# A norm's broadcast row made from repeated scale columns instead of a diagonal, and fp32 products of constants in the waits of four residual norms

## The chip, the cores and the metric

The kernel runs on one core of a Trainium2 chip. The metric is the device time of one execution in microseconds (us). A time before is the median of three runs, and one execution was recorded by the profiler.

## The reference, cut to what matters

Two transformer blocks follow each other on x of 512 tokens by 1024 channels, in fp32. The first block has a gated mixer with a convolution branch and a feed-forward part. The second has two layers, one with attention and one with a pooling mixer, each followed by a gated feed-forward part. What matters here is the norm around each residual of the second block:

```
def rmsnorm_2(x, g):
    y = x * lax.rsqrt(jnp.mean(x * x, axis=-1, keepdims=True) + RMS_EPS)
    return y * g

for layer in range(2):
    g = norm_g[layer]
    u = rmsnorm_2(h, g[0])
    m = mixer(u)                          # attention, then pooling
    h = h + rmsnorm_2(m, g[1])            # residual norms r1, r3
    u = rmsnorm_2(h, g[2])
    h = h + rmsnorm_2(swiglu(u), g[3])    # residual norms r2, r4
```

## The kernel before

Everything is held transposed: channels on the 128 partitions in eight chunks (C = 8), the 512 tokens along the free dimension. Weights are split into a high and a low fp32r part (ScalarE copies, VectorE subtracts: `split_hi`, `split_lo`), and each 128x512 block of a product is 24 matmuls: eight chunks times high by high, low by high, high by low (`block`, L396 to L398). Each engine has its own hand-written program, and semaphores tie them together: an instruction waits until a semaphore has reached a count.

A norm needs, for each token, the inverse root of the mean of squares, and needs it as a 128x512 tile that holds this row on every partition. The steps are the same for all nine norms (n1, nb, na, n2, nf in the first block, r1 to r4 in the second):

- PE sums the squares over the partitions with one-column matmuls into bank 6 (`pe_sum_last`, L521 for the running sum ACC and L525 for the last square), which gives a 128x4 tile: token 128 i + p stands in row p, column i.
- VectorE makes the mean (`dve_mean`, L553), POOL raises it to the power -0.5 into STAT (`pool_rsqrt`, L587; semaphore n_rs).
- VectorE multiplies the identity by the four columns into a 128x512 tile DG of four diagonals (`diag`, L562; semaphore n_dg).
- PE multiplies a matrix of ones by DG (`pe_bcast`, L531), one fp32 matmul of 512 columns, which the profile shows as two records. Bank 7 (RB) now holds the row on all partitions.

For r1 and r3, x is renewed chunk by chunk (`dve_renew`): VectorE multiplies m by RB (L762) and adds to x (L764), ScalarE multiplies by the next gain into XG (L787) and into the high part (L788), and VectorE makes the low part (L779). The next stage begins with plain fp32 products of XG with raw weights (`pe_phase_renewed`, L467), two of 512 columns for each chunk, and goes on with split products (L396 on). Their scale is not yet known: the next norm's mean of squares follows from sums that don't need the renewed x, namely of x times m and of m times m (SXM and SMM), which PE sums over the partitions (`pe_sum_cross`, L543). `dve_next_mean` joins them (four small VectorE operations), POOL raises to the power, `diag` and `pe_bcast_next` (L549) broadcast it into bank 5. The products of the last chunk for these sums, x*m (L715), m*m into SMM (L721) and x*m into SXM (L724), are put under the power and under the broadcast of r1; r3 has them on lines of its own (L2610, L2614, L2617).

For r2 the renewed x goes to the pooling mixer: `pool_tokens` multiplies two chunks by a group's weights (L1666, 16 records a group), ScalarE scales the result by the next norm's scale (L1998), `pool_windows` multiplies by the window matrices (L1680), and ScalarE and VectorE make squares, m and cross sums of each of eight outputs. PE's order there is written out by hand: tokens of group 0, then for each group g tokens of g + 1 and windows of g. r3 follows. For r4 the chunks are added (L745, L741) and stored.

On PE, r1 and r3 run in the order sums, broadcast, cross sums, products of the renewed x. On VectorE the order is mean, last x*m product, diagonal, the two last cross sums, then for each chunk multiply and add; after chunk 2 the next mean, after chunk 4 the next diagonal, and low parts after chunks 3, 5 and 7 and at the end.

Of the kernel before, what the change touches and what calls it, by code (L numbers as in the profile page):

```python
# [16 lines left out]
ALU = mybir.AluOpType  # L17
ACT = mybir.ActivationFunctionType

P = 128  # L20
# [55 lines left out]
def build_program(nc, xT, vec, ada_w, w_in, w_out, ffi, ffo, ln_rows, ws, bs, att_w, att_out, bf, pe, w1, w2,  # L76
                  pool_w, f2i, f2o, outT):
    ctx = ExitStack()
    with ctx:
# [189 lines left out]
        n_dg = sem("norm_diagonal")  # L269
# [189 lines left out]
        def pe_phase_renewed(name, q):  # L459

            pe_, n, xg = nc.tensor, N0[name], C + C * (name == "ffi2")
            for t in range(2):
                pe_.wait_ge(ld[t], 16 * (ROUND[name] + 1))
            for k in range(C):
                pe_.wait_ge(n_xg, xg + k + 1)
                for t in range(2):
                    m = pe_.matmul(PS[2 + t][:, :], RAW[t][:, k * P:(k + 1) * P], XG[:, k, :], start=k == 0,  # L467
                                   stop=k == C - 1)
                    if k == C - 1:
                        m.then_inc(mm, 1)  # L470
                if k == 5:
                    pe_bcast_next(q)
            for t in (2, 3):
                pe_.wait_ge(ev[t % 2], O0[name] // 2)
                block(n + t, t % 2, C, HH, HL, 0, PS[t % 2], True, True, q.lo)
            with nc.tensor.Fori(1, G[name]) as g:
                for t in range(4):
                    pe_.wait_ge(ev[t % 2], O0[name] // 2 + 2 * g + t // 2)
                    block(n + 4 * g + t, t % 2, C, HH, HL, 0, PS[t % 2], True, True)
# [49 lines left out]
        def pe_bcast(nj_, bank=None):  # L529
            nc.tensor.wait_ge(n_dg, nj_.turn)  # L530
            nc.tensor.matmul((RB if bank is None else bank)[:, :], ONE[:, :], DG, start=True, stop=True).then_inc(n_rb, 1)  # L531
# [15 lines left out]
        def pe_bcast_next(nj_):  # L547
            nc.tensor.wait_ge(n_dg, nj_.turn)
            nc.tensor.matmul(RB2[:, :], ONE[:, :], DG, start=True, stop=True).then_inc(n_rb, 1)  # L549
# [4 lines left out]

        def dve_diag(nj_, width, mean=True):
            if mean:
                dve_mean(nj_, width)
            diag(nj_, 4)

        def diag(nj_, col):  # L560
            nc.vector.wait_ge(n_rs, nj_.count)
            nc.vector.tensor_tensor(DG.rearrange("p (i t) -> p i t", i=TC),  # L562
                                    IDN[:, :].rearrange("p (i t) -> p i t", i=1).to_broadcast([P, TC, P]),
                                    STAT[:, col:col + 4].rearrange("p (i t) -> p i t", t=1).to_broadcast([P, TC, P]),
                                    ALU.mult).then_inc(n_dg, 1)
# [152 lines left out]
        def dve_cross(m, b, js):  # L718

            nc.vector.wait_ge(n_mms, 9 * js + m + 1)  # L720
            nc.vector.tensor_tensor(SMM, SMM, TMM[:, b, :], ALU.add).then_inc(n_mms, 1)  # L721
            nc.vector.wait_ge(n_xm, 8 * js + m - 7)
            nc.vector.wait_ge(n_xms, 9 * js + m + 1)
            nc.vector.tensor_tensor(SXM, SXM, TXM[:, b, :], ALU.add).then_inc(n_xms, 1)  # L724
# [25 lines left out]
        def dve_renew(r, q, js, xs, gain, use, spread=True, under_power=None, under_broadcast=None):  # L750

            dve_mean(r, D)
            if under_power is not None:
                under_power()
            dve_diag(r, D, mean=False)
            if under_broadcast is not None:
                under_broadcast()
            nc.vector.wait_ge(n_rb, r.turn)
            for k in range(C):
                if k >= 2:  # L760
                    nc.vector.wait_ge(xs, k - 1)
                nc.vector.tensor_tensor(TMP[:, k % 2, :], M[:, k, :], RB[:, :], ALU.mult).then_inc(n_t, 1)  # L762
                nc.vector.wait_ge(n_t, r.t + k + 1)
                nc.vector.tensor_tensor(X[:, k, :], X[:, k, :], TMP[:, k % 2, :], ALU.add).then_inc(xs, 1)  # L764
                if k == 2:
                    dve_next_mean(q, js)
                if k == 4 and spread:
                    diag(q, 12)
                if gain is not None and k in (3, 5, 7):
                    use((k - 3) // 2)  # L770
            if gain is not None:
                for k in range(3, C):
                    use(k)
# [392 lines left out]
        def _(pe_):  # L1166
# [862 lines left out]
        def _(dve):  # L2029
# [29 lines left out]
            for n in range(HEAD_N):  # L2059
                block_added(n)  # L2060
                if n in (1, 2, 3):
                    squares_added(n - 1)
                if n == 5:
                    dve_mean(nj["n1"], D)
                if n == 6:
                    dve.wait_ge(const_ready, 1)
                    dve_diag(nj["n1"], D, mean=False)
# [120 lines left out]
            for n in range(16):  # L2188
# [14 lines left out]
                if n == 14:  # L2203
# [7 lines left out]
                    dve_diag(nj["nb"], DA)  # L2211
# [31 lines left out]
            dve_diag(nj["na"], DA, mean=False)  # L2243
# [36 lines left out]
            dve_diag(nj["n2"], D, mean=False)  # L2280
# [69 lines left out]
            dve_diag(nj["nf"], D, mean=False)  # L2350
# [6 lines left out]
            for k in range(C):  # L2357
# [7 lines left out]
                if k == 6:  # L2365
                    diag(nj["q0"], 12)
# [211 lines left out]

            def last_cross():
                dve_cross(C - 1, 1, 1)  # L2580
            dve_renew(nj["r1"], nj["q1"], 1, xs[1], g1_, dve_low(nj["q1"], xs[1], g1_),
                      under_power=lambda: last_product("att_out"), under_broadcast=last_cross)
# [4 lines left out]
            dve_renew(nj["r2"], nj["q2"], 2, xs[2], None, None, spread=False,  # L2587
                      under_power=lambda: last_product("ffo1"), under_broadcast=lambda: dve_cross(C - 1, 1, 2))
# [23 lines left out]
            def pool_cross(o, b):  # L2612
                dve.wait_ge(n_mms, 27 + o + 1)
                dve.tensor_tensor(SMM, SMM, TMM[:, b, :], ALU.add).then_inc(n_mms, 1)  # L2614
                dve.wait_ge(n_xm, 16 + o)
                dve.wait_ge(n_xms, 27 + o + 1)
                dve.tensor_tensor(SXM, SXM, TXM[:, b, :], ALU.add).then_inc(n_xms, 1)  # L2617
            for o in range(C - 1):
# [3 lines left out]
                      under_power=lambda: pool_product(C - 1, 1), under_broadcast=lambda: pool_cross(C - 1, 1))  # L2622
# [3 lines left out]
            dve_diag(nj["r4"], D)  # L2626
# [82 lines left out]
```

## Time and profile before

| | |
|---|---|
| median of 3 runs | 1730.98 us (1729.67 to 1731.14) |
| the profiled execution: time, span | 1730.87 us, 1729.2 us |
| busy: PE, VectorE (DVE), ScalarE (ACT), POOL | 1675.1, 903.0, 626.2, 208.5 us |
| granted clock of PE, mean | 0.981 of full |

The span runs from the first to the last instruction. PE's busy time counts matmuls whose ends are modelled and overlap, so a busy PE is not a PE at its peak; the granted clock has to be read beside it. PEld are PE's weight loads. A record "128x512" is 128 partitions by 512 columns.

### The profile page before, as it was taken

The page shows a single profiled execution, that of the slowest core. Times are in us where ns is not written, and L with a number is a line of the kernel's source. Part 1 is how long each engine was busy: PE and PEld are TensorE (multiplying, and loading weights), DVE is VectorE, ACT ScalarE, POOL GpSimd, SP SyncE. Part 2 cuts the span into 40 slices and gives each one's busy share as a digit, 9 for nine tenths or more (in the row PEclk, how much of TensorE's full clock was granted, in tenths as well). Part 3 has the DMA queues.
Part 4 walks back from the last instruction along what each step waited for, and adds up shares of the span by engine and source line. Part 5 has one row for each costly group of instructions (what it writes and reads, how often), then busy time and mean ns, then how long its engine had stood idle before and what let it go on. Part 6 is the DMA issues. An engine that isn't in the chain of part 4 may idle for free.

```text
span 1729.2 us, 22141 instructions
## 1 busy us (share of the span) xinstructions
PE 1675.1 (97%) x8311; PEld 1328.1 (77%) x8311; DVE 903.0 (52%) x1361; ACT 626.2 (36%) x930; POOL 208.5 (12%) x197
## 2 busy tenths in 40 slices
PE   5999999999999999999999999999998999999996
PEld 4667788888888867777776888888887688888885
DVE  6756765444334473766667444444337644444223
ACT  2224443323223262655555333333226433333221
POOL 1101008997000030000000000003000000000000
PEclk9999999999999999999999999999998899999998
DMA  9573224554333241111111322233211222223221
GB/s 364 175 220 107 87 85 161 190 172 146 110 101 100 78 112 62 50 37 50 38 46 34 128 97 97 97 105 106 100 41 49 81 94 94 97 96 124 100 67 49
DMA packets 48589, 179.28 MB, mean 104 GB/s; under 512 B 5969, under 2 KB 6641, under 8 KB 48273
## 3 DMA queue, kind: packets, MB, share of 16 engines
q1 hardware_dynamic: 43600, 162.04, 27.6%
q0 software_dynamic: 3776, 14.78, 2.8%
q10 hardware_dynamic: 1152, 1.66, 0.4%
q8 instruction: 38, 0.62, 0.2%
q14 instruction: 23, 0.18, 0.0%
HBM read 173.04 MB, written 2.10 MB: 101 GB/s over the span
## 4 chain that ended last, share of the span: by engine, by line
PE 71%; issue 22%; DVE 4%; DMA 1%; ACT 1%; SPq 1%; POOL 0%; ACTq 0%; POOLq 0%; DVEq 0%
PE bank L396 15%; PE bank L397 15%; PE bank L398 15%; PE bank L1494 3%; PE bank L1496 2%; PE bank L1495 2%; PE bank L1602 2%; PE bank L1558 2%; PE bank L1577 1%; PE bank L1268 1%; PE bank L1220 1%; DMA conv<-in_ada_w 1%; PE bank L1666 1%; PE bank L1222 1%; PE bank L1221 1%
## 5 line engine op out<-in xcount | busy, mean ns | idle before, releaser
L322 DVE TENSOR_TENSOR w_lo<-raw,w_hi 128x1024 fp32r<-128x1024 f32 (+1 forms) x229 | 313.6, 1370 | 581.4 <-ACT w_hi L318 581.2
L318 ACT ACTIVATE w_hi<-raw 128x1024 fp32r<-128x1024 f32 (+1 forms) x229 | 258.0, 1127 | 568.2 <-PE bank L398 487.8
L396 PE MATMUL bank<-h_hi,w_hi 128*128 128x512 f32 x1136 | 449.1, 395 | 0.5 <-DVE w_lo L322 0.5
L397 PE MATMUL bank<-h_lo,w_hi 128*128 128x512 f32 x1136 | 443.3, 390 | 0.0
L398 PE MATMUL bank<-h_hi,w_lo 128*128 128x512 f32 x1136 | 443.0, 390 | 0.0
L396 PEld LDWEIGHTS bank<-h_hi,w_hi 128*128 128x128 f32 x1136 | 213.8, 188 | 50.6 <-issue 5.4
L397 PEld LDWEIGHTS bank<-h_lo,w_hi 128*128 128x128 f32 x1136 | 213.9, 188 | 44.9 <-issue 1.7
L398 PEld LDWEIGHTS bank<-h_hi,w_lo 128*128 128x128 f32 x1136 | 213.9, 188 | 44.8
L396 PE MATMUL bank<-hid_hi,w_hi 128*128 128x512 f32 x528 | 205.6, 389 | 0.0
L397 PE MATMUL bank<-hid_lo,w_hi 128*128 128x512 f32 x528 | 205.4, 389 | 0.0
L398 PE MATMUL bank<-hid_hi,w_lo 128*128 128x512 f32 x528 | 205.4, 389 | 0.0
L587 POOL TENSOR_TENSOR stat<-stat,nhalf 128x4 f32<-128x4 f32 x9 | 12.8, 1424 | 1044.9 <-DVE stat L553 1044.9
L396 PEld LDWEIGHTS bank<-hid_hi,w_hi 128*128 128x128 f32 x528 | 99.1, 188 | 21.1 <-issue 0.4
L397 PEld LDWEIGHTS bank<-hid_lo,w_hi 128*128 128x128 f32 x528 | 99.1, 188 | 20.6
L398 PEld LDWEIGHTS bank<-hid_hi,w_lo 128*128 128x128 f32 x528 | 99.1, 188 | 20.4
L1098 POOL TENSOR_SCALAR m_out<-m_out,c_act 128x1024 f32<-128x1024 f32 x24 | 70.7, 2947 | 3.9 <-DMA m_out<-in_ada_w 2.9
L814 ACT ACTIVATE hid_hi<-tmp 128x512 f32 (+1 forms) x44 | 27.8, 633 | 117.2 <-DVE tmp L831 117.2
L1940 ACT ACTIVATE scores<-scores,att_stat 128x512 f32<-128x512 f32 (+3 forms) x96 | 52.9, 552 | 34.5 <-DVE att_stat L2492 34.1
L811 ACT ACTIVATE tmp<-tmp 128x512 f32<-128x512 f32 x44 | 27.8, 632 | 84.3 <-DVE tmp L824 84.3
L1494 PE MATMUL bank<-h_hi,w_hi 128*128 128x512 f32 x128 | 54.4, 425 | 0.0
L833 DVE TENSOR_TENSOR hid_lo<-tmp,hid_hi 128x512 f32 (+1 forms) x44 | 30.5, 693 | 38.5 <-ACT hid_hi L814 38.5
L1496 PE MATMUL bank<-h_hi,w_lo 128*128 128x512 f32 x128 | 50.2, 392 | 0.0
(414 smaller groups left out, 2049.6 us busy)
## 6 DMA issues: line engine op xcount, KB each, us to landing
raw<-in_f2i SPq DMA_DIRECT2D x88, 512.0 KB, 3.3
raw<-in_ffi SPq DMA_DIRECT2D x44, 512.0 KB, 3.4
raw<-in_f2o SPq DMA_DIRECT2D x32, 704.0 KB, 4.0
ada_w<-in_ada_w SPq DMA_DIRECT2D x24, 512.0 KB, 4.6
m_out<-in_ada_w POOLq DMA_DIRECT2D x24, 512.0 KB, 3.7
raw<-in_att_w SPq DMA_DIRECT2D x23, 512.0 KB, 3.3
raw<-in_ffo SPq DMA_DIRECT2D x16, 704.0 KB, 4.1
raw<-in_w_in SPq DMA_DIRECT2D x16, 512.0 KB, 6.0
```

Source lines behind the costliest of these rows:

```text
L318: nc.scalar.activation(WH[par][:, 0:kc * P], RAW[s][:, 0:kc * P], ACT.Copy).then_inc(whi, count)
L322: nc.vector.tensor_tensor(WL[par][:, 0:kc * P], RAW[s][:, 0:kc * P], WH[par][:, 0:kc * P].bitcast(F32), ALU.subtract).then_inc(wlo, count)
L396: pe_.matmul(bank[:, :], w_h, hi[:, k0 + k, :], start=start and k == 0, stop=False)
L397: pe_.matmul(bank[:, :], w_h, lo[:, k0 + k, :], start=False, stop=False)
L398: last = pe_.matmul(bank[:, :], w_l, hi[:, k0 + k, :], start=False, stop=stop and k == kc - 1)
L1098: pool.tensor_scalar(w, w, CACT[:, i % C:i % C + 1], None, ALU.mult).then_inc(late_mul, 1)
L1494: pe_.matmul(PS[t][:, :], w_h, hi[:, k, :], start=first, stop=False)
L1495: pe_.matmul(PS[t][:, :], w_h, lo[:, k, :], start=False, stop=False)
L1496: m = pe_.matmul(PS[t][:, :], w_l, hi[:, k, :], start=False, stop=last)
L1558: m = pe_.matmul(QB[:, half, off:off + L], lhs, rhs, start=kind != "fox", stop=True)
L1602: m = pe_.matmul(bank[q, i * P:(i + 1) * P], vt[:, j, q], part_of(PT, G_ % 2, half, off + j * P, P), start=(kind == "fox" and j == 0), sto ...
L1940: act.activation(sc, sc, ACT.Exp, scale=-1.0, bias=AST[:, 0, col:col + 1], accum_out=AST[:, 1, col:col + 1]).then_inc(a6["ex"], 1)
```

## The change

- No norm makes a diagonal. `pe_bcast` waits for the power itself (n_rs) and makes four matmuls: the stationary operand is one column of STAT repeated 128 times, the moving operand the identity, and each writes 128 columns of the bank. `pe_bcast_next` is the same with columns 12 to 15.
- `pe_filler(count)` issues plain fp32 products of ones (128x128) with the table of constants VEC (128x363) into bank 4; nobody reads them. Two stand between the sums and the broadcast of r1 to r4, three behind the broadcast of r1 to r3, and three ahead of the sums of r3.
- In r1 and r3 the cross sums move from behind the broadcast into the products of the renewed x, after chunk 1.
- On VectorE `dve_renew` waits for the power before the last x*m product; product and m*m sum stand under the broadcast; the x*m sum stands behind chunk 0; the next mean stands behind chunk 3 (r1, r3) or chunk 1 (r2).

```
-        def pe_phase_renewed(name, q):
+        def pe_phase_renewed(name, q, js):
...
+                if k == 1:
+                    pe_sum_cross(q, js)
                 if k == 5:
                     pe_bcast_next(q)
...
-        def pe_bcast(nj_, bank=None):
-            nc.tensor.wait_ge(n_dg, nj_.turn)
-            nc.tensor.matmul((RB if bank is None else bank)[:, :], ONE[:, :], DG, start=True, stop=True).then_inc(n_rb, 1)
+        def pe_filler(count):
+
+            for _ in range(count):
+                nc.tensor.matmul(PS[4][:, 0:NVEC], ONE[:, :], VEC[:, :], start=True, stop=True)
+
+        def pe_bcast(nj_, bank=None, col=4):
+            nc.tensor.wait_ge(n_rs, nj_.count)
+            dst = RB if bank is None else bank
+            for i in range(TC):
+                m = nc.tensor.matmul(dst[:, i * P:(i + 1) * P], STAT[:, col + i:col + i + 1].to_broadcast([P, P]), IDN[:, :],
+                                     start=True, stop=True)
+            m.then_inc(n_rb, 1)
...
         def pe_bcast_next(nj_):
-            nc.tensor.wait_ge(n_dg, nj_.turn)
-            nc.tensor.matmul(RB2[:, :], ONE[:, :], DG, start=True, stop=True).then_inc(n_rb, 1)
+            pe_bcast(nj_, RB2, 12)
...
-        def dve_renew(r, q, js, xs, gain, use, spread=True, under_power=None, under_broadcast=None):
+        def dve_renew(r, q, js, xs, gain, use, product, cross_m, cross_x):
 
             dve_mean(r, D)
-            if under_power is not None:
-                under_power()
-            dve_diag(r, D, mean=False)
-            if under_broadcast is not None:
-                under_broadcast()
+            nc.vector.wait_ge(n_rs, r.count)
+            product()
+            cross_m()
             nc.vector.wait_ge(n_rb, r.turn)
...
-                if k == 2:
+                if k == 0:
+                    cross_x()
+                if k == (3 if gain is not None else 1):
                     dve_next_mean(q, js)
-                if k == 4 and spread:
-                    diag(q, 12)
...
             pe_sum_last(nj["r1"])
+            pe_filler(2)
             pe_bcast(nj["r1"])
-            pe_sum_cross(nj["q1"], 1)
-            pe_phase_renewed("ffi1", nj["q1"])
+            pe_filler(3)
+            pe_phase_renewed("ffi1", nj["q1"], 1)
             pe_down("ffo1", ff[1]["hid_lo"])
             pe_sum_last(nj["r2"])
+            pe_filler(2)
             pe_bcast(nj["r2"])
+            pe_filler(3)
             pe_sum_cross(nj["q2"], 2)
...
+            pe_filler(3)
             pe_sum_last(nj["r3"])
+            pe_filler(2)
             pe_bcast(nj["r3"])
-            pe_sum_cross(nj["q3"], 3)
-            pe_phase_renewed("ffi2", nj["q3"])
+            pe_filler(3)
+            pe_phase_renewed("ffi2", nj["q3"], 3)
             pe_down("ffo2", ff[2]["hid_lo"])
             pe_sum_last(nj["r4"])
+            pe_filler(2)
             pe_bcast(nj["r4"])
```

The functions `diag` and `dve_diag` go; where another norm called `dve_diag`, only `dve_mean` is left or nothing.

## Rows read from the trace of the kernel before

**Rows 1.** Page: busy us (share of span) of each engine; the clock in 40 slices.
```profile
PE 1675.1 (97%) x8311; PEld 1328.1 (77%) x8311; DVE 903.0 (52%) x1361; ACT 626.2 (36%) x930; POOL 208.5 (12%) x197
...
PEclk9999999999999999999999999999998899999998
```

**Rows 2.** Chain of waits in r1: start us, us, what.
```profile
926.84 1.42 POOL stat L587
928.28 0.70 DVE tmp L562
929.03 1.41 PE bank L531 x2
930.44 3.37 PE bank L543 x16
933.81 11.84 PE bank L467 x24
```

**Rows 3.** Timeline of r1: start us, us, engine, line, operation, tiles [idle before <-releaser].
```profile
924.65 0.95 PE L521 MATMUL bank<-ones,tmp 128*128 128x1 f32 x8
...
926.67 0.68 DVE L715 TENSOR_TENSOR h_scratch<-m_out,x_res 128x512 f32<-128x512 f32 x1
...
930.48 0.69 DVE L762 TENSOR_TENSOR tmp<-m_out,bank 128x512 f32<-128x512 f32 x1 [0.29 <-PE bank L531]
...
931.92 0.72 ACT L787 ACTIVATE x_gained<-x_res,vec_sb 128x512 f32<-128x512 f32 x1 [4.38 <-DVE x_res L764]
...
936.37 9.28 PE L467 MATMUL bank<-x_gained,raw 128*128 128x512 f32 x21
...
949.38 0.79 PE L396 MATMUL bank<-h_hi,w_hi 128*128 128x512 f32 x1
```

**Rows 4.** Windows: us, then busy us (instructions) of PE, PEld, DVE, ACT, POOL, then clock, DMA.
```profile
930.00:937.00 7.00, 7.00 (x22) 4.97 (x22) 6.46 (x14) 4.37 (x7) 1.01 (x1) 0.53 0.00 0
1304.00:1308.00 4.00, 4.00 (x18) 3.75 (x17) 3.49 (x6) 0.00 (x0) 0.00 (x0) 0.50 0.84 281
1328.00:1335.00 7.00, 3.57 (x27) 3.02 (x25) 6.65 (x13) 6.93 (x13) 0.00 (x0) 1.00 0.00 0
1335.00:1342.00 7.00, 4.43 (x18) 3.56 (x19) 4.53 (x9) 0.34 (x1) 1.38 (x1) 0.57 0.00 0
```

**Rows 5.** Timeline of r2 and the pool.
```profile
1300.14 1.38 POOL L587 TENSOR_TENSOR stat<-stat,nhalf 128x4 f32<-128x4 f32 x1 [100.20 <-DVE stat L553]
...
1304.41 0.69 DVE L762 TENSOR_TENSOR tmp<-m_out,bank 128x512 f32<-128x512 f32 x1 [0.96 <-PE bank L531]
...
1307.37 9.09 PEld L1666 LDWEIGHTS bank<-pool_w_gained,x_res 128*128 128x128 f32 x32
...
1316.48 1.97 PEld L1680 LDWEIGHTS bank<-pool_window,pool_z_tok 128*128 128x128 f32 x16
...
1319.76 0.69 DVE L2598 TENSOR_TENSOR h_scratch<-m_out,x_res 128x512 f32<-128x512 f32 x1 [1.69 <-ACT h_scratch L2015]
```

**Rows 6.** Timeline of r3.
```profile
1335.13 1.16 PE L521 MATMUL bank<-ones,tmp 128*128 128x1 f32 x8 [1.99 <-DVE tmp L2604]
...
1338.27 1.38 POOL L587 TENSOR_TENSOR stat<-stat,nhalf 128x4 f32<-128x4 f32 x1 [28.04 <-DVE stat L553]
...
1342.54 0.69 DVE L762 TENSOR_TENSOR tmp<-m_out,bank 128x512 f32<-128x512 f32 x1 [0.96 <-PE bank L531]
...
1361.83 0.80 PE L396 MATMUL bank<-h_hi,w_hi 128*128 128x512 f32 x1
```

**Rows 7.** Timeline of r4.
```profile
1712.60 1.01 POOL L587 TENSOR_TENSOR stat<-stat,nhalf 128x4 f32<-128x4 f32 x1 [364.25 <-DVE stat L553]
...
1716.19 1.28 DVE L745 TENSOR_TENSOR tmp<-m_out,bank 128x512 f32<-128x512 f32 x2 [1.85 <-PE bank L531]
```

**Rows 8.** Timeline: broadcast's weight loads inside a block, n2 and then nf.
```profile
242.18 0.30 PEld L531 LDWEIGHTS bank<-tmp,ones 128*128 128x128 f32 x2 [0.57 <-DVE tmp L562]
...
611.83 0.31 PEld L531 LDWEIGHTS bank<-tmp,ones 128*128 128x128 f32 x2
```

More of the change, by code:

```diff
@@ L268, in build_program @@
         n_rs = sem("norm_power")
-        n_dg = sem("norm_diagonal")
         n_rb = sem("norm_broadcast")
@@ L553, in dve_mean @@
             nc.vector.tensor_scalar(STAT[:, 0:4], NS[:, 0:4], 1.0 / width, EPS, ALU.mult, ALU.add).then_inc(n_ms, 1)
[L555 to L565, printed above, removed]
         def dve_next_mean(nj_, js):
@@ L718, in dve_cross, with dve_cross_m, dve_cross_x @@
         def dve_cross(m, b, js):
+            dve_cross_m(m, b, js)
+            dve_cross_x(m, b, js)
+        def dve_cross_m(m, b, js):
             nc.vector.wait_ge(n_mms, 9 * js + m + 1)
             nc.vector.tensor_tensor(SMM, SMM, TMM[:, b, :], ALU.add).then_inc(n_mms, 1)
+        def dve_cross_x(m, b, js):
             nc.vector.wait_ge(n_xm, 8 * js + m - 7)
@@ L2064, in _ @@
                     dve_mean(nj["n1"], D)
-                if n == 6:
-                    dve.wait_ge(const_ready, 1)
-                    dve_diag(nj["n1"], D, mean=False)
             split_lo(0, 0, 0, C)
@@ L2210, in _ @@
                     gated(1)
-                    dve_diag(nj["nb"], DA)
+                    dve_mean(nj["nb"], DA)
                     mixed(2)
@@ L2242, in _ @@
             dve_mean(nj["na"], DA)
-            dve_diag(nj["na"], DA, mean=False)
             dve_parts(nj["na"], CA, lambda k: YA[:, k, :], lambda k: vcol("on_a", k))
@@ L2279, in _ @@
             dve.tensor_tensor(SHL[:, :, 1], MOD[:, 32:40], SHL[:, :, 0].bitcast(F32), ALU.subtract).then_inc(lead_sh, 1)
-            dve_diag(nj["n2"], D, mean=False)
             def lead_scaled(t):
@@ L2349, in _ @@
             dve_with_gain(C - 1, 1)
-            dve_diag(nj["nf"], D, mean=False)
             dve.wait_ge(n_rb, nj["nf"].turn)
@@ L2364, in _ @@
                     split_lo(N0["att5"] + 4, 0, 0, C, count=4)
-                if k == 6:
-                    diag(nj["q0"], 12)
                 if k >= 6:
@@ L2577, in _ @@
             g1_ = lambda k: vcol("norm_g2", 16 + k)
-            def last_cross():
-                dve_cross(C - 1, 1, 1)
             dve_renew(nj["r1"], nj["q1"], 1, xs[1], g1_, dve_low(nj["q1"], xs[1], g1_),
-                      under_power=lambda: last_product("att_out"), under_broadcast=last_cross)
+                      lambda: last_product("att_out"), lambda: dve_cross_m(C - 1, 1, 1), lambda: dve_cross_x(C - 1, 1, 1))
             last_split("att_out", dve_step)
@@ L2586, in _ @@
             m_phase("ffo1", "r2", 2)
-            dve_renew(nj["r2"], nj["q2"], 2, xs[2], None, None, spread=False,
-                      under_power=lambda: last_product("ffo1"), under_broadcast=lambda: dve_cross(C - 1, 1, 2))
+            dve_renew(nj["r2"], nj["q2"], 2, xs[2], None, None, lambda: last_product("ffo1"),
+                      lambda: dve_cross_m(C - 1, 1, 2), lambda: dve_cross_x(C - 1, 1, 2))
             split_lo(N0["ffi2"] + 2, 0, 2, C, count=3)
@@ L2612, in pool_cross, with pool_cross_m, pool_cross_x @@
             def pool_cross(o, b):
+                pool_cross_m(o, b)
+                pool_cross_x(o, b)
+            def pool_cross_m(o, b):
                 dve.wait_ge(n_mms, 27 + o + 1)
                 dve.tensor_tensor(SMM, SMM, TMM[:, b, :], ALU.add).then_inc(n_mms, 1)
+            def pool_cross_x(o, b):
                 dve.wait_ge(n_xm, 16 + o)
@@ L2621, in _ @@
             dve_renew(nj["r3"], nj["q3"], 3, xs[3], g3_, dve_low(nj["q3"], xs[3], g3_),
-                      under_power=lambda: pool_product(C - 1, 1), under_broadcast=lambda: pool_cross(C - 1, 1))
+                      lambda: pool_product(C - 1, 1), lambda: pool_cross_m(C - 1, 1), lambda: pool_cross_x(C - 1, 1))
             phase_renewed("ffi2", dve, dve_step, lambda g, t: dve_ffi_scaled("ffi2", ff[2], g, t, 3))
@@ L2625, in _ @@
             m_phase("ffo2", "r4")
-            dve_diag(nj["r4"], D)
+            dve_mean(nj["r4"], D)
             dve.wait_ge(ev[1], O0["ffo2"] // 2 + 4)
```

## The prediction

> **What bounds the kernel now.** I read the page first: TensorE (PE) is busy 97% of a span of 1729.2 us and the row of the granted clock shows 9 nearly everywhere [rows 1]. So only two things pay: PE's idle stretches, and the stretches in which PE looks busy at the lower of its two clock levels. Each of the nine norms could have both; four (r1 to r4) stand at the end of a matmul stage, with nothing else for PE. I then took the chain of waits through r1, because it names what ends last: POOL's power, VectorE's diagonal, PE's broadcast, PE's cross sums, then the products of the renewed x [rows 2]. The timeline gives the length of each piece [rows 3], and the windows the clock [rows 4]. What the reader is to see: after r1's sums PE has only the broadcast, and the clock is 0.53 of full over 930 to 937 us. After r2 it is 0.50 over 1304 to 1308, around r3 0.57. So each wait is paid twice, as latency and as half-rate work behind it. Over 1328 to 1335 PE was busy only 3.57 of 7.00 us and the clock stayed 1.00 [rows 4].
>
> I call T the start of the first product with the broadcast row (L762; L745 in r4).
>
> **Waits before T.** The power takes 1.41 us in r1 and 1.38 in r2 and r3, but 1.01 in r4 [rows 2, 5 to 7]. The difference is what VectorE does meanwhile: in r1 the last x*m product starts 0.17 us before the power [rows 3]. The change moves that product behind the power, so I take 1.01 in all: 0.40, 0.37, 0.37 us saved. The Trainium skill, "SBUF — State Buffer", section "Who interferes with whom", says a VectorE operation with two SBUF inputs and a GpSimd operation that reads SBUF exclude each other, the later one waiting for the whole of the earlier. By that the power waits from 926.84 to 927.35, or 0.51; r1's rows show 0.40, and the rows decide.
>
> From the power's end to T it now takes 2.23 us in r1 (928.25 to 930.48), and 2.89 in r2 and r3 (1301.52 to 1304.41, 1339.65 to 1342.54): diagonal 0.70, then the broadcast at a full or falling clock. After the change two things run side by side. PE: four matmuls of 128 columns, eight records. The nearest rows are the pool's window products, 128 to 143 columns with a new weight load each, 16 records in 1.97, so 1.0 us. VectorE: product and m*m sum, 0.68 each [rows 3], together 1.3 us. So VectorE sets T, at 1.3 us. Saved: 0.93, 1.59 and 1.59. In r4 no such work follows, so there the broadcast counts: 1713.61 to 1716.19 is 2.58 us [rows 7], against 1.0 and some 0.15 of hand-over: 1.4 saved. If a repeated column loaded slower than a dense one, 1.0 would be too low; no row shows one. Bounds: 0.87, the two records of the old form at full clock, and 1.7, half the cross sums' 3.37 at the low clock [rows 2].
>
> **Fillers.** 363 of 512 columns of a plain fp32 record, which issues every 0.43 us at full clock ((9.28 - 0.59)/20, [rows 3]); two records each, so 0.61 us, at half clock 1.22. Two take 1.22 us and stand under the mean and the power (0.25 + 1.01 = 1.26). Three take 1.83 and stand under 2.16 us from T to the first gained chunk (930.48 to 932.64, [rows 3]). So they cost nothing at full clock, with 0.04 us to spare in the first place. Their cover is gone at half clock: 2.44 and 3.66 us, on PE ahead of the broadcast and of the first products.
>
> **From T to the end of the renewed products (r1, r3).** Now 18.90 us in r1 (930.48 to 949.38) and 19.29 in r3 (1342.54 to 1361.83) [rows 3, 6], with cross sums and first products at half rate. After: 2.25 to the first chunk; eight chunks of four records, 8 x 1.74 = 13.9; 0.2 of waiting for chunk 1, because the x*m sum (0.68) now stands between chunks 0 and 1; the cross sums, which move into PE's busy part, 1.8 (half of 3.37 is 1.69, the window products' rate gives 1.97); the second broadcast 1.0; 0.1 at chunk 4. This is because the next norm's mean waits for the cross sums on VectorE, and the chunks from 4 queue behind it. Sum 19.25. So nothing is gained here: moving the cross sums out of the wait and filling it with constants gives back what the clock wins. r1 net 0.40 + 0.93 - 0.35 = 1.0 us.
>
> **r2 and the pool.** T goes from 1304.41 to 1302.45. The x*m sum is done at 1304.5 (two chunk operations and the sum), the cross sums end at 1306.3, and the pool's first products start there instead of at 1307.37. The 32 records to 1316.48 take 9.11 us [rows 5], at first at half rate [rows 4]; at 0.215 each they take 6.9, and 0.15 waits for chunk 3, behind the next mean. So the window products start at 1313.35, 3.1 us earlier. ScalarE and VectorE take over from there. VectorE idled 1.69 us before its first pool product [rows 5], so the shift passes through; where its chunk updates and weight splits bind instead, only 0.65 does. I take 3.1, as that idle row is the nearest.
>
> **r3 and r4.** r3's sums: from L521 to the power 3.14 us, against 2.19 in r1 at full clock [rows 3, 6]; the three fillers ahead of them save 0.95 and end as the sums become possible. r3 in all 0.95 + 0.37 + 1.59 + 0.04 = 2.95. r4 1.4.
>
> **The other norms.** In nf the weight load of the broadcast stands directly behind the block's matmul, so the diagonal's 0.70 was covered by PE's queue; likewise in na, nb and q0, whose rows look the same (four in all). There only 0.13 each is lost (1.0 for 0.87): -0.5. n2 did wait 0.57 for the diagonal [rows 8], of which 0.3 is left as a gain after the dearer form. n1 lies in the opening, where transfers decide: 0.
>
> **Sum.** 1.0 + 3.1 + 2.95 + 1.4 - 0.5 + 0.3 = 8.2 us. The profiled execution took 1730.87 us around its span of 1729.2; the median of the three runs is 1730.98, so it stands for them. Prediction 1722.7.
>
> **Rivals.**
> *The clock falls all the same, in one wait.* For it: in r1 the engine did one-column sums, then waited for the power and the diagonal, and the broadcast at 929.03 found the clock falling (1.41 us for what takes 0.87 at full clock, [rows 2]); one-column sums remain in every wait, and in r2 they stand right ahead of the pool. Against it: the stretch 1328 to 1335 held 1.00 with PE half idle. Then the fillers stand in front at half rate: three end 1.4 us after the first chunk, which itself takes 1.74 more. r1 would lose 3.5 of its gain, r3 5.6, r2 6: left are 2 to 5 us, 1726 to 1729. The skill's page "TensorE: Matmul & The Clock Gate", section "A second HAM failure mode: psum-queue depth-cycling", says small gaps between groups of matmuls let the clock swing; no run here shows how small.
> *It falls in two or all of r1 to r3: slower.* Each wait then costs 2.5 to 3 us more than today: with all three +8, 1739; with two, about 1733. It decides as soon as the two fillers ahead of a broadcast run at half rate (2.44 us against 1.26).
> *The pool's gain doesn't pass through*: 0.65 for 3.1, 1725.2.
> *Repeated columns load dear*: at 3 us a broadcast, T comes no earlier, and some seven broadcasts inside blocks cost 2 each: about 1737.
>
> **How the numbers follow.** About 0.2% (3.5 us) is what a measurement of this kernel tells from no change. Forecast as summed 0.60, 1720 to 1725; pool not passed through 0.08; one fall 0.20; two or more falls 0.08; dear columns 0.04. Faster is the first two and half of one fall: 0.78. Same is the rest of one fall: 0.10, and 0.02 of two falls. Slower 0.10. The range leaves out the two slow cases and the worst single falls: 1720 to 1728.5; the lower end is the sum with the cheap broadcast (0.87) and nothing lost in blocks or in waiting for chunks.
>
> **What would show it.** Clock at the higher level through all four waits; L762 1.3 us after the power's end, the power 1.01; the window products 3 us sooner; no change from T to the first block of the renewed stages. It is wrong if a window of r1 to r3 shows 0.5, if a filler ends after the power or the first chunk, or if a broadcast takes over 1.3 us.

## The result and the profile after

The changed kernel takes 1719.41 us, the median of 5 runs (1715.14 to 1723.73), against 1729.67 us of the kernel before in 5 runs beside them; the ratio is 0.9938, 95% interval 0.9925 to 0.9952. It is faster by 10.3 us, where 8.2 were forecast, and its time lies 0.6 us below the low end of the range, 1720.0. The profiled execution took 1723.73 us around a span of 1722.0 us, at a mean clock of 0.990 of full (before 0.981).

The page of the changed kernel, PE and PEld with their busy time, and the clock in 40 slices [rows 1]:

```profile
PE 1677.1 (97%) x8423; PEld 1333.5 (77%) x8423; DVE 892.5 (52%) x1349; ACT 625.8 (36%) x930; POOL 211.1 (12%) x197
...
PEclk9999999999999999999999999999999999999998
```

PE is as busy as before, with 112 more records. VectorE, which makes no diagonals now, is 10.5 us less busy. The clock row differs in one place: the two 8s of before in the region of r2 and r3 are gone, the last slice is as it was.

Timeline of r1 after (before: [rows 3], and its chain [rows 2]). L522 and L526 are the sums, L533 the fillers, L539 the new broadcast, L553 the cross sums, L466 the products of the renewed x, L395 the first split block:

```profile
925.18 0.95 PE L522 MATMUL bank<-ones,tmp 128*128 128x1 f32 x8
...
926.94 1.47 PE L533 MATMUL bank<-vec_sb,ones 128*128 128x363 f32 x4
...
927.37 1.04 POOL L584 TENSOR_TENSOR stat<-stat,nhalf 128x4 f32<-128x4 f32 x1 [292.08 <-DVE stat L562]
928.44 0.69 DVE L712 TENSOR_TENSOR h_scratch<-m_out,x_res 128x512 f32<-128x512 f32 x1 [1.16 <-POOL stat L584]
...
928.46 1.16 PE L539 MATMUL bank<-ident,stat 128*128 128x128 f32 x8
929.05 0.68 DVE L721 TENSOR_TENSOR h_scratch<-h_scratch 128x512 f32<-128x512 f32 x1
929.45 2.00 PE L533 MATMUL bank<-vec_sb,ones 128*128 128x363 f32 x6
929.65 0.69 DVE L762 TENSOR_TENSOR tmp<-m_out,bank 128x512 f32<-128x512 f32 x1
...
931.97 3.81 PE L466 MATMUL bank<-x_gained,raw 128*128 128x512 f32 x8 [0.52 <-ACT x_gained L787]
935.62 1.84 PE L553 MATMUL bank<-ones,h_scratch 128*128 128x1 f32 x16
...
948.57 0.79 PE L395 MATMUL bank<-h_hi,w_hi 128*128 128x512 f32 x1
```

The power takes 1.04 us where it took 1.41, and T comes at 929.65, 1.24 us after the power's end at 928.41, where it was 2.23. The broadcast (928.46 to 929.45) and VectorE's product and sum (to 929.65) are about equally long. The two fillers end where the power ends, the three others before the first chunk comes: 0.52 us of idle time is left at 931.97. From T to the first block it is 18.92 us (18.90 before).

Windows of the changed kernel, columns as in [rows 4]: r1, r2's wait, the first of the pool, r3, and a place far from all four norms:

```profile
930.00:937.00 7.00, 6.48 (x27) 3.50 (x25) 5.50 (x9) 5.31 (x8) 0.00 (x0) 1.00 0.01 2
1298.00:1304.00 6.00, 5.71 (x31) 3.87 (x30) 3.74 (x7) 4.30 (x10) 1.01 (x1) 1.00 0.48 133
1304.00:1308.00 4.00, 4.00 (x22) 3.53 (x22) 3.11 (x9) 0.64 (x1) 1.01 (x1) 0.73 0.84 328
1333.00:1340.00 7.00, 6.47 (x34) 4.41 (x34) 5.58 (x11) 1.33 (x2) 1.01 (x1) 1.00 0.00 0
...
855.00:859.00 4.00, 4.00 (x28) 3.32 (x30) 2.83 (x9) 1.43 (x2) 0.00 (x0) 0.57 0.31 113
```

The clock holds its higher level in the waits of r1, r2 and r3 (0.53 and 0.57 before in r1 and r3). In this execution it still fell once in these stages, behind r2's cross sums (0.73 over 1304 to 1308). r2's sums, the pool, r3's sums and r4 in the timeline ([rows 5] to [rows 7]):

```profile
1297.17 0.95 PE L522 MATMUL bank<-ones,tmp 128*128 128x1 f32 x8
...
1299.35 1.01 POOL L584 TENSOR_TENSOR stat<-stat,nhalf 128x4 f32<-128x4 f32 x1 [100.20 <-DVE stat L562]
...
1301.61 0.69 DVE L762 TENSOR_TENSOR tmp<-m_out,bank 128x512 f32<-128x512 f32 x1
...
1303.68 1.95 PE L553 MATMUL bank<-ones,h_scratch 128*128 128x1 f32 x16 [0.28 <-DVE h_scratch L726]
...
1305.48 8.84 PE L1669 MATMUL bank<-pool_w_gained,x_res 128*128 128x256 f32 x32
...
1314.16 1.95 PE L1683 MATMUL bank<-pool_window,pool_z_tok 128*128 128x129 f32 x16
...
1332.59 1.05 PE L522 MATMUL bank<-ones,tmp 128*128 128x1 f32 x8 [0.15 <-DVE tmp L2599]
...
1706.74 1.01 POOL L584 TENSOR_TENSOR stat<-stat,nhalf 128x4 f32<-128x4 f32 x1 [359.48 <-DVE stat L562]
...
1709.06 1.28 DVE L747 TENSOR_TENSOR tmp<-m_out,bank 128x512 f32<-128x512 f32 x2 [2.40 <-PE bank L539]
```

The pool's first 32 products take 8.84 us here, since the fall hit them (9.42 before on PE; the 9.09 of [rows 5] are its weight loads). A second profile of the same kernel, taken beside the experiments, had no fall there:

```profile
1303.93 7.40 PE L1669 MATMUL bank<-pool_w_gained,x_res 128*128 128x256 f32 x32
1311.16 1.95 PE L1683 MATMUL bank<-pool_window,pool_z_tok 128*128 128x129 f32 x16
```

**Stage lengths.** The experiments are read by the same four distances, in us, each the difference of two starts in a timeline: from the first of the sums to the first split block (r1, r3), from r2's sums to r3's sums (the pool between), and in r4 from the power's end to T. Before, r2's sums start at 1297.96. In the second profile r1 runs from 923.62 to 947.01, r2's and r3's sums start at 1295.62 and 1329.59, and r3's block at 1352.98. The stages between them agree in all five profiles: 348.6 us from r1's first block to r2's sums, 350.8 from r3's first block to r4's power. Each row of the table is one execution.

| profile | r1 | r2 to r3 | r3 | r4 | sum against before |
|---|---|---|---|---|---|
| before | 24.73 | 37.17 | 26.70 | 2.58 | |
| changed, on record | 23.39 | 35.42 | 23.39 | 1.31 | -7.7 |
| changed, second profile | 23.39 | 33.97 | 23.39 | 1.32 | -9.1 |
| no fillers | 25.37 | 38.02 | 26.30 | 1.32 | -0.2 |
| broadcast alone | 24.01 | 35.06 | 26.36 | 1.32 | -4.4 |

### The profile page after: what moved, and what is told of

It reads as the page before. It is cut to its first block, busy times and chain, and to the rows that moved or that the text cites. A ratio compares the mean times of both kernels' runs of the same rounds, so it can differ in the third digit from the quotient of the medians.

```text
span 1722.0 us, 22355 instructions
## 1 busy us (share of the span) xinstructions
PE 1677.1 (97%) x8423; PEld 1333.5 (77%) x8423; DVE 892.5 (52%) x1349; ACT 625.8 (36%) x930; POOL 211.1 (12%) x197
## 4 chain that ended last, share of the span: by engine, by line
PE 92%; DVE 4%; DMA 1%; SPq 1%; ACT 1%; issue 1%; POOL 0%; DVEq 0%; ACTq 0%
PE bank L395 22%; PE bank L397 22%; PE bank L396 22%; PE bank L1494 3%; PE bank L1496 2%; PE bank L1495 2%; PE bank L1602 2%; PE bank L1558 2%; PE bank L1577 1%; PE bank L466 1%; PE bank L1268 1%; PE bank L1220 1%; DMA conv<-in_ada_w 1%; PE bank L1222 1%; PE bank L1221 1%; PE bank L1451 1%
## 5 line engine op out<-in xcount | busy, mean ns | idle before, releaser
L395 PE MATMUL bank<-h_hi,w_hi 128*128 128x512 f32 x1136 | 449.0, 395 | 0.5 <-DVE w_lo L321 0.5
L395 PEld LDWEIGHTS bank<-h_hi,w_hi 128*128 128x128 f32 x1136 | 213.8, 188 | 50.1 <-issue 5.1
L395 PE MATMUL bank<-hid_hi,w_hi 128*128 128x512 f32 x528 | 205.6, 389 | 0.0
L395 PEld LDWEIGHTS bank<-hid_hi,w_hi 128*128 128x128 f32 x528 | 99.1, 188 | 21.1 <-issue 0.4
```

What stands on the lines that cost most here:

```text
L395: pe_.matmul(bank[:, :], w_h, hi[:, k0 + k, :], start=start and k == 0, stop=False)
```

## The experiments

My theory: the gain is the clock held through the waits by the fillers, together with the shorter way from the power to T. Rivals: that the shorter way alone brings it; that fillers in one wait move the fall to a later one; that the runs were faster for another reason than the waits. The fillers together with the old diagonals were not run, so it is not shown whether they would hold the clock in the longer wait.

**The changed kernel again, and the same without fillers.** The first is the changed kernel as it is; the second drops every call of `pe_filler`:

```
-            pe_filler(2)
             pe_bcast(nj["r1"])
-            pe_filler(3)
...
```

> The changed kernel, unaltered, for another profile and more executions. Theory: the change shortens the stages of r1 to r4 by about the same amount in every execution (from r1's sums to the first block of its renewed stage 23.4 us in the profile after, r3's 23.4, r2 with the pool 33 to 35.4), and what differs between executions of one kernel is where else the clock falls (in the profile after: near 128, 169, 616, 855 and 1306 us, 24 us at the low level). Then the spans of the executions lie on a line against their mean clock, with 0.4 to 0.5 us of time for each us at the low level, and this profile shows some of those places without a fall. Rival: the executions differ for another reason (transfers); then spans and clocks are unrelated and the falls stand at the same places.

> The changed kernel without any filler. Theory: the clock falls in r1, r2 and r3 again (0.5 in at least two of the three), the broadcast takes 1.5 us or more there instead of 0.97 and the first products run at half rate: 4 to 8 us slower than with fillers. Rival: the fillers do nothing, since the broadcast comes sooner and the cross sums stand elsewhere; then the time is that of the changed kernel within 2 us and the clock holds.

Measured: again 1720.41 us (6 runs; ratio 0.9942, 0.9928 to 0.9955), without fillers 1729.54 (12 runs; 1.0002, 0.9994 to 1.0011), the kernel before on that chip 1729.0 (23 runs). The windows of r1 and of the pool without fillers:

```profile
926.00:930.00 4.00, 1.78 (x8) 1.49 (x8) 2.69 (x5) 0.36 (x1) 0.69 (x1) 0.64 0.00 0
930.00:937.00 7.00, 6.12 (x19) 3.37 (x19) 4.45 (x7) 5.31 (x8) 0.00 (x0) 0.72 0.01 2
...
1304.00:1308.00 4.00, 4.00 (x18) 3.91 (x19) 1.55 (x5) 0.00 (x0) 0.00 (x0) 0.50 0.81 301
```

PE is busy 1.78 of the 4 us around T (928.57), and the clock falls there. So in the new order of work the whole gain hangs on the fillers: without them it is no faster than before. It is even worse in r1 and r2 (25.37 and 38.02). In r1 the cross sums that used to stand in the wait now lengthen the products behind it. In r2 they still stand in the wait, but begin 6.51 us after r2's sums instead of 6.20, since VectorE makes the x*m sum only behind chunk 0: PE idles 2.11 us for it. The rest of r2's 0.85 us comes in the cross sums and in the pool's first products behind them (9.82 us, 9.42 before).

**The broadcast alone.** The kernel before with only the repeated columns in place of the diagonal:

```
-            nc.tensor.wait_ge(n_dg, nj_.turn)
-            nc.tensor.matmul((RB if bank is None else bank)[:, :], ONE[:, :], DG, start=True, stop=True).then_inc(n_rb, 1)
+            nc.tensor.wait_ge(n_rs, nj_.count)
+            for i in range(TC):
+                m = nc.tensor.matmul(dst[:, i * P:(i + 1) * P], STAT[:, col + i:col + i + 1].to_broadcast([P, P]), IDN[:, :],
+                                     start=True, stop=True)
```

> The kernel before with the repeated-column broadcast in place of the diagonals, VectorE's order otherwise as before, no fillers, cross sums behind the broadcast. Theory: each of r1 to r4 loses the diagonal's 0.7 us and no more, the clock falls as before: 2 to 4 us faster than before. Rival: the new form is what brings the gain; then 7 to 10 us faster.

Measured: 1726.06 us (11 runs; ratio 0.9982, 0.9973 to 0.9991), 3 us below the kernel before. Its r1 in the timeline:

```profile
927.00 1.42 POOL L586 TENSOR_TENSOR stat<-stat,nhalf 128x4 f32<-128x4 f32 x1 [292.05 <-DVE stat L556]
...
928.48 1.16 PE L533 MATMUL bank<-ident,stat 128*128 128x128 f32 x8 [1.76 <-POOL stat L586]
929.47 2.77 PE L547 MATMUL bank<-ones,h_scratch 128*128 128x1 f32 x16
929.67 0.69 DVE L761 TENSOR_TENSOR tmp<-m_out,bank 128x512 f32<-128x512 f32 x1 [0.95 <-PE bank L533]
```

Eight records of repeated columns take 1.0 us to the next instruction: they don't load dearly. T comes 1.25 us after the power. But the cross sums behind it run at a falling clock (2.77 us for what takes 1.84 at full), and of 0.98 us gained ahead of T, 0.72 is left at the first block. So the broadcast by itself is a gain of 3 us, in the order of before; the new order without fillers gives these 3 us away, and the fillers win 9.

**Product and sum under the power again.** The changed kernel, with VectorE's last x*m product and its m*m sum put back ahead of the wait for the power:

```
-            nc.vector.wait_ge(n_rs, r.count)
             product()
             cross_m()
```

> The changed kernel with the last x*m product and the m*m sum back under the power, so that VectorE doesn't wait for the power. Theory: the power takes 1.4 us again in r1, r2 and r3 (0.4 more), and T comes 1.1 us after its end instead of 1.3, set by the broadcast: +0.2 us each, no difference to be measured. Rival, after the Trainium skill's page SBUF - State Buffer, section Who interferes with whom: the power waits for every VectorE operation with two SBUF inputs that starts ahead of it, here 1.2 us for the two, so T comes about 0.8 us later in each and the kernel is 2 to 3 us slower.

Measured: 1721.54 us (5 runs; ratio 0.995, 0.9937 to 0.9963). The interval overlaps that of the changed kernel, so the runs alone show no difference. The stages do: r1 takes 23.76 us, r2 to r3 34.35 and r3 23.77, each 0.37 to 0.38 longer than in the changed kernel's second profile, 1.1 in all. That lies between the expected 0.6 and the rival's 2 to 3.

```profile
926.72 0.68 DVE L712 TENSOR_TENSOR h_scratch<-m_out,x_res 128x512 f32<-128x512 f32 x1
926.89 1.41 POOL L584 TENSOR_TENSOR stat<-stat,nhalf 128x4 f32<-128x4 f32 x1 [292.08 <-DVE stat L562]
927.32 0.68 DVE L721 TENSOR_TENSOR h_scratch<-h_scratch 128x512 f32<-128x512 f32 x1
...
928.36 1.16 PE L539 MATMUL bank<-ident,stat 128*128 128x128 f32 x8 [0.43 <-POOL stat L584]
...
929.56 0.69 DVE L761 TENSOR_TENSOR tmp<-m_out,bank 128x512 f32<-128x512 f32 x1 [1.55 <-PE bank L539]
```

The power is back at 1.41 us (1.38 in r2 and r3), 0.37 more in each, against the 0.37 to 0.40 that the prediction gave this step. T still comes 1.26 us after the power, with VectorE idle for 1.55 us ahead of it: now the broadcast alone sets it, and it is as long as the two VectorE operations were. The Trainium skill, "SBUF — State Buffer", section "Who interferes with whom", lets a VectorE operation with two SBUF inputs and a reading GpSimd operation exclude each other. Here the sum at 927.32 starts in the middle of the power and takes its usual 0.68 us, and the power is no longer with two such operations beside it than with one [rows 2]. So these rows bear out a price of 0.37 us for the operation that was there first, and show no exclusion of the second. When within its 1.41 us the power reads is not shown.

**Twice the fillers, and only those ahead of the broadcasts.** The first has 4 in place of 2 and 6 in place of 3; the second drops the three behind each broadcast of r1 to r3:

```
-            pe_filler(2)
+            pe_filler(4)
             pe_bcast(nj["r1"])
-            pe_filler(3)
+            pe_filler(6)
```

```
             pe_filler(2)
             pe_bcast(nj["r1"])
-            pe_filler(3)
```

> The changed kernel with twice the fillers in each place (four ahead of each broadcast, six behind it, six ahead of r3's sums). Theory: a filler is 0.61 us of PE at full clock and free only where a wait covers it. In the profile after the two end 0.3 us before the broadcast can start, the three 0.6 us before the first gained chunk; the added ones are then late by 0.9 us ahead of each of four broadcasts, by 1.0 to 1.3 us behind three, by 1.4 us ahead of r3's sums: 7 to 9 us slower than the changed kernel, at the same clock. Rival: PE has more room in these waits than that, and more work only holds the clock better: no difference, or 1 to 2 us faster.

> The changed kernel without the three fillers behind the broadcasts of r1, r2 and r3; the two ahead of each broadcast and the three ahead of r3's sums stay. [...] Rival: the two ahead of the broadcast are enough; then the same within 1 us.

Measured: doubled 1729.02 us (11 runs; ratio 0.9996, 0.9987 to 1.0005), two only 1725.13 (7 runs; 0.9972, 0.9961 to 0.9983). Doubled, r1:

```profile
926.63 2.69 PE L533 MATMUL bank<-vec_sb,ones 128*128 128x363 f32 x8
927.05 1.04 POOL L584 TENSOR_TENSOR stat<-stat,nhalf 128x4 f32<-128x4 f32 x1 [292.09 <-DVE stat L562]
...
929.15 1.05 PE L539 MATMUL bank<-ident,stat 128*128 128x128 f32 x8
930.04 3.83 PE L533 MATMUL bank<-vec_sb,ones 128*128 128x363 f32 x12
```

The power is done at 928.09 and PE comes to the broadcast at 929.15: 1.06 us late; the six behind it take 3.66 us where 2.2 are free. The mean clock of its profile is 0.991 (0.990 and 0.992 in the two of the changed kernel), so this is the price of fillers beyond their cover, and each costs the forecast 0.61 us (3.66/6). The gain is used up by it. Two only: r1 held its clock, but the windows of r2 and r3 show the fall:

```profile
1301.00:1305.00 4.00, 4.00 (x15) 3.37 (x15) 3.11 (x9) 1.72 (x2) 1.01 (x1) 0.57 0.58 232
1335.00:1339.50 4.50, 4.03 (x6) 1.76 (x7) 4.04 (x7) 3.91 (x7) 0.00 (x0) 0.62 0.00 0
```

By the medians the three fillers behind each broadcast are worth 4.7 us, about half of the gain; the rival's 1 us is excluded. r3 is 24.95 us long here, 1.56 more than with them. The fall behind r2 proves less: with three fillers there the pool's first products took 8.84 us in two of six profiles and 7.40 in four, and here they take 8.84 too. The profile is of the fastest of the seven executions (1721.67 us); what the slower ones lost beyond this is not shown.

**Cross sums back in the wait.** In r1 and r3 the cross sums stand behind the broadcast, in place of the three fillers, and the x*m sum ahead of T:

```
             pe_bcast(nj["r1"])
-            pe_filler(3)
+            pe_sum_cross(nj["q1"], 1)
```

> The changed kernel with r1's and r3's cross sums back behind the broadcast, in the place of the three fillers (VectorE makes the x*m sum ahead of T for that); r2 unchanged. Theory: the cross sums are 1.8 us of PE that the wait of 2.2 us would hide at full clock, and moving them into PE's busy part gave that back; so if the clock holds, r1 and r3 get 1.7 us shorter behind T and 0.6 longer ahead of it, 2 us faster in all. They are one-column matmuls, though: if those don't hold the clock it falls here, and each of r1 and r3 is 2 to 3 us longer, 4 to 6 us slower in all. I expect the fall in at least one of the two.

Measured: 1720.35 us (5 runs; ratio 0.9951, 0.9937 to 0.9965), within the uncertainty of the changed kernel and not the 4 to 6 us slower that I expected. r1 from sums to block is 23.37 us (924.87 to 948.24), against 23.39. But the clock fell, once in r1 and once in r3:

```profile
933.00:937.00 4.00, 4.00 (x6) 1.54 (x5) 3.83 (x10) 3.68 (x6) 0.95 (x1) 0.57 0.01 4
1339.00:1343.00 4.00, 3.78 (x8) 1.73 (x9) 3.85 (x8) 4.00 (x7) 0.00 (x0) 0.60 0.00 0
```

Leaving the 1.84 us of cross sums in the wait saves as much as the fall behind it costs. The mean clock of this profile is 0.988 at a span of 1721.7 us, against 0.990 at 1722.0 us in the changed kernel's first profile: the clock by itself is not the measure. So behind the broadcast of r1 and r3, fillers and useful work come to the same time.

**One wait alone.** The changed kernel with the fillers of r3 only (ahead of its sums, and around its broadcast):

```
-            pe_filler(2)
             pe_bcast(nj["r1"])
-            pe_filler(3)
...
-            pe_filler(2)
             pe_bcast(nj["r2"])
-            pe_filler(3)
...
-            pe_filler(2)
             pe_bcast(nj["r4"])
```

> The changed kernel with the fillers of r3 alone; r1, r2 and r4 have none. Without any filler the time was 1729.5, with all 1720.4, and r3's stage was 2.9 us shorter with them. Theory (each wait's gain stands by itself, as the prediction summed them): 2.5 to 3.5 us below the kernel without fillers, 1726 to 1727. Rival (a fall kept away comes back at a later wait, so that only all of them together gain): less than 1 us below it, over 1728.5.

Measured: 1726.94 us (11 runs; ratio 0.9981, 0.9972 to 0.9990). That is 2.6 us below the kernel without fillers by the medians and 0.21% or 3.6 us by the ratios; r1 and the pool show the low level, r3 the higher:

```profile
930.00:937.00 7.00, 5.25 (x6) 2.19 (x7) 5.29 (x9) 5.32 (x8) 0.00 (x0) 0.51 0.01 2
1304.00:1308.00 4.00, 1.89 (x10) 1.60 (x9) 3.14 (x5) 0.56 (x2) 0.00 (x0) 0.50 0.96 358
1334.00:1341.00 7.00, 6.39 (x40) 4.93 (x40) 6.39 (x12) 4.70 (x9) 0.30 (x1) 1.00 0.01 2
```

r3 takes 23.39 us (1338.48 to 1361.87), just as with all the fillers, though the clock fell in both waits ahead of it. So r3's gain stands by itself, and the fall kept away there does not come back: the clock is 1.00 from 1345 to 1712 us. That r1 and r2 behave alike was assumed when the prediction added them up; no run fills one of them alone.

**More waits filled, and its three parts.** Can falls far from r1 to r4 be avoided too? One kernel has three edits on top of the change: nb's sums in three parts between the block's products (against the fall near 169 us), q0's cross sums moved into the renewed products behind chunk 1 (against the one at 616 us), and a fourth filler behind r2's broadcast. The three then ran one by one:

```
-                if n == 14 and k == 5:
-                    pe_sum_parts(nj["nb"], [Y[:, 2, 0:S], Y[:, 3, 0:S]], CA)
+                if n == 14 and k in (3, 4, 5):
...
+                    part_ = (Y[:, 2, 0:S], Y[:, 3, 0:S], ACC)[e]
...
-            pe_sum_cross(nj["q0"], 0)
...
+                if k == 1:
+                    pe_sum_cross(nj["q0"], 0)
...
-            pe_filler(3)
+            pe_filler(4)
```

> The changed kernel with three further long stretches of one-column sums broken up: nb's sums in three parts between matmuls of the block (near 167 us), q0's cross sums moved behind chunk 1 of its products (near 616 us), and a fourth filler behind r2's broadcast. Theory: the falls near 169 and 616 us, 3.4 to 6.8 us each at the low level in every profile so far, cost 0.4 us of time for each us and are what is left of the same kind; without them the kernel is 2.5 to 5 us faster than the changed one and its mean clock is 0.995 or more. Rival: PE has slack there, since other engines set the pace; then the clock rises and the time doesn't change.

> The changed kernel with one of the three edits of the kernel with more waits filled: the norm ahead of the convolution's output has its sums split in three, between the block's products. Theory (the fall near 169 us cannot be kept away so, and a fall that is kept away at one place comes back at the next short wait): the run with three edits showed 0.7 us more at 199 us, so 0.5 to 1.5 us slower than the changed kernel, 1720.5 to 1722. Rival (this edit, by putting one-column products where the engine would otherwise stream, is what made the three slower): 3 to 4 us slower, 1723 to 1725.

> The changed kernel with the second of the three edits: the cross sums of q0 stand inside the renewed products, behind the second chunk, in place of ahead of them. The stage from 616 to 633 us was 3.4 us shorter in the run with three edits, since the clock held there, and the clock fell at 642 us in place of it. Theory (the fall is put off, and costs about as much where it comes): between 2 us faster and 1 us faster than the changed kernel, 1717.5 to 1719.5. Rival (a fall kept away is a gain that stays): 3.4 us faster, 1716 to 1717. A second rival (this edit is what made the three slower): 1722 or more.

> The changed kernel with the third of the three edits: four fillers in place of three behind the broadcast of r2. The run with three edits had the same offset ahead of r2's norm and behind the pool (4.12 and 4.13 us). Theory: the fourth filler lengthens the wait by its 0.61 us or less, and where the clock would have fallen in the pool it gives back the 1.5 us of that fall: between 1 us faster and 0.6 us slower than the changed kernel. Rival: 2 us slower or more.

Measured: the three together 1724.47 us (10 runs; ratio 0.9965, 0.9952 to 0.9979); sums in parts 1721.03 (5 runs; 0.9947), cross sums later 1724.07 (6 runs; 0.9965, 0.9953 to 0.9977), fourth filler 1720.9 (5 runs; 0.9945). The expected gain of the three failed. The first and the third edit can't be told from the changed kernel. The split sums did not even keep their fall away (0.66 over 165 to 175 us; 0.71 and 0.83 in the two profiles of the changed kernel). With the fourth filler the pool's first products took 7.40 us, as they do in most profiles with three. The second edit alone loses as much as all three, and its windows show how:

```profile
616.00:623.00 7.00, 7.00 (x31) 4.14 (x30) 3.48 (x9) 6.94 (x11) 0.65 (x1) 1.00 0.00 0
638.00:641.00 3.00, 0.08 (x1) 0.00 (x0) 2.84 (x6) 2.00 (x3) 0.00 (x0) 0.94 0.96 297
641.00:647.00 6.00, 5.70 (x13) 4.46 (x14) 4.01 (x7) 3.40 (x4) 0.00 (x0) 0.50 0.54 206
```

The clock held at 616 us (0.57 in the changed kernel's second profile), and PE was 3.25 us earlier at 630. But it then came to a block whose bank VectorE had not yet read:

```profile
640.63 0.62 DVE L2402 TENSOR_TENSOR k_win<-bank,tmp 128x512 f32<-128x512 f32 x1
...
641.30 0.80 PE L395 MATMUL bank<-h_hi,w_hi 128*128 128x512 f32 x1 [3.22 <-DVE k_win L2402]
```

All that was won there was waited out, and in that wait the clock fell, for as long as it had at 616: at 648 us the kernel was 3.1 us behind the changed kernel's second profile (a block at 647.70 that stands at 644.57 there). The rival that a fall kept away is a gain that stays is refuted at this place, and my theory (1717.5 to 1719.5) too: it lacked the engine that came next. The second rival, that this edit made the three slower, came true.

## Why the prediction was right in its mechanism and wrong in its sum

Against the five runs on record the forecast of 1722.7 lies 3.3 us high: the time before was 1.2 us lower than the base of the sum (1729.67 against 1730.87), and the change won 10.3 us in place of 8.2. Five runs scatter over 8.6 us, so the terms are better sized with more of them. Over the 11 runs of the changed kernel (5 on record, 6 again) the median is 1720.07, at the very edge of the range and 2.6 us under the forecast.

- **Power 1.01, T 1.3 us behind it, 1.4 us in r4**: 1.01 to 1.04, 1.24 to 1.25, and 1.27 won in r4. Right.
- **Fillers free at full clock, 0.61 us each**: right, by the 0.52 us left ahead of the first chunk and by the doubled ones.
- **The clock holds in r1 to r3**: right up to the pool, and without the fillers the new order wins nothing. It was the step with the largest rivals (one fall 0.20, more 0.08). No profile of the changed kernel shows two falls in these stages, and repeated columns are not dear. One fall did come in the profile on record, in the first products of the pool; but it cost 1.45 us (35.42 against 33.97) and not 6: the rival had it in front of T, with the fillers at half rate, and it came behind them.
- **From T to the end of the renewed products 19.25 us**: 18.92 in r1 and 18.91 in r3. The renewed products with their waits took 14.0 (14.2 forecast: the 0.3 us of waits shrank to 0.1), the cross sums 1.70 and the second broadcast 0.89. So r1 won 1.34 us where 1.0 was forecast, and r3 3.31 where 2.95 was.
- **Moving the cross sums gives back what the clock wins**: both orders take 23.4 us, but in the other order the clock fell. What it would give with the clock held, no run shows.
- **The pool passes 3.1 us on**: 3.2 in the second profile, 1.75 in the one on record, which had a fall behind r2. By the broadcast alone 2.1 of this is won, though the clock falls.
- **The other norms, 0.2 us lost in all**: 0.3 won. In the profile on record the clock falls at the same three places as before between the sums of nb and those of r1 (near 169, 616 and 855 us). From the one to the other it is 758.09 us (167.09 to 925.18), where it was 758.37 (166.28 to 924.65), and 758.04 to 758.10 in five profiles of the experiments with falls at these places. n2 wins 0.4 of it (PE's products are 0.88 us later than before ahead of n2's broadcast and 0.48 behind it); the four broadcasts inside blocks cost some 0.1 in all, where 0.13 us each had been put down.

The steps that failed are terms of the sum. The largest is its base: "the median of the three runs is 1730.98, so it stands for them". The forecast was taken off the one profiled execution, 1730.87 us. The 62 executions of the kernel before that ran beside the experiments have a median of 1729.38 (1725.52 to 1732.99), and the three that the prediction knew are the slowest three of the five on record. So the base was 1.5 us high. The second is the size of the gain: the four stages win 9.1 us where the pool's clock holds (1.34 + 3.20 + 3.31 + 1.26) against 8.45 forecast for them, and the other norms 0.3 in place of -0.2: together 1.15. The two make up the 2.6 us, and what the stages and the other norms win, 9.4 us, is what the medians differ by (9.3), so no gain is left over for another cause.

What differs between executions goes with the clock at other places. Between the two profiles of the same changed kernel, PE's instructions are 0.1 us apart ahead of 855 us (853.68 against 853.75), 1.6 behind it (r1's sums 923.62 against 925.18; the window 855 to 859 above has 0.57, the second profile has 1.00 there, below), and 3.0 behind the pool's first products:

```profile
855.00:859.00 4.00, 4.00 (x38) 3.07 (x39) 3.13 (x12) 1.32 (x2) 0.00 (x0) 1.00 0.30 108
```

That is all of the difference of their spans, 1722.0 and 1719.0 us. Over the 11 executions spans run from 1713.4 us (clock 0.996) to 1722.0 (0.990), the longer the lower the clock: 8.6 us for some 21 us more at half clock (0.006 of the span, twice), or 0.4 for each, at the low end of the 0.4 to 0.5 expected. The range's low end held no such term: it was built from the costs of the change alone. Its named terms come to some 1.8 us, or 1720.9, so the 1720.0 had 0.9 to spare; 1.5 us for the base would have put it below the measured time. What decides in each execution whether the clock falls at 128, 186 or 855 us is open.

## What to carry to other kernels

A short wait of TensorE is paid twice when its clock falls in it, and products of constants that end just before the awaited operand gave the second payment back here; count them against the cover at full clock, because those beyond it cost their whole length (0.61 us each here, and twice as many used up the gain). Where useful work can stand in the wait, try it first: it came to the same time here. Before a fall is kept away, look which engine PE meets next: gained time is worth nothing where another engine's chain ends later, and the new wait can let the clock fall again. And make the sum against the median of many executions, not of one that happens to agree with three.

## What was not expected of the hardware

- VectorE's second two-input operation started in the middle of POOL's power and did not lengthen it beyond the first one's 0.37 us.
- Executions of one kernel differ by up to 8.6 us (1713.4 to 1722.0) with the same instructions, the longer the lower their mean clock (0.996 to 0.990); in two profiles the difference stands where the clock falls in one and not in the other.
- Where the fall at 616 us was kept away, PE idled 3.22 us at 638 and the fall came there: 0.50 over 641 to 647 us.
